# Dense feed-forward: the last body of the loop by token tile with the next stage's transposes in it, and the small projection at the mixer's end

## The edit

In layer 0 the plain projection moves out of the stretch behind the feed-forward to the end of the mixer, with its weights in `proj_w` in place of a ring slot. The last body of the feed-forward is written out: its `down` products are made for token tile 0 first, then for tile 1, and the transposes of tile 0 of `x` stand ahead of the last `down` of tile 1. ScalarE and VectorE do tile 0's squares, residual, weight splits and tile split inside that body. The result of the projection stays in the memory of `hT`, and its second tile is copied elsewhere before layer 1 writes there.

```diff
# ring plan: the projection's weights no longer take a slot
-        if layer % 2 == 0:
-            plan[at] = (layer, "proj")
-            at += 1
# SyncE, in the loads of the feed-forward
+            def load_plain(layer):
+
+                sp.wait_ge(unit_ready, UNITS * (layer + 1))
+                sp.dma_start(proj_w, ple_w_proj[layer].rearrange("(k p) c -> p k c", p=P)).then_inc(proj_in, 16)
...
                         if isinstance(body, int):
                             sp.wait_ge(*released(LOOPS[0] - RING + n))
...
+                        if isinstance(body, int) and n == 2:
+                            load_plain(0)
                         dst = ring[:, ring_slot(n), :].rearrange("p (k c) -> p k c", k=NK if j < 2 else 2)
                         sp.dma_start(dst, ffn_views[j][2 * body + i]).then_inc(slot_in[ring_slot(n)], 16)
# TensorE, the last body
                 if more == "end":
-                    down(-1, last=True)
+
+                    gate_up(0)
+                    down(-1)
+                    for j in range(FF_BLOCKS - 1):
+                        gate_up(j + 1)
+                        down(j, tiles=(0,), done=ffn.first_tile_done)
+                    down(FF_BLOCKS - 1, tiles=(0,), done=ffn.first_tile_done, last=True)
+                    for j in range(FF_BLOCKS - 1):
+                        down(j, tiles=(1,))
+                    pe.wait_ge(x_done, X_COUNT(0, 1, 0))
+                    turn_split_tile(0, "xt", x, 0)
+                    down(FF_BLOCKS - 1, tiles=(1,), last=True)
                     return
# TensorE, the mixer's end
+                if layer % 2 == 0:
+                    side_turn(layer)
                 for t in range(NT):
                     pe.wait_ge(xn_done, 2 * NT * layer + NT + t + 1)
                     if layer % 2 == 0:
                         pe.wait_ge(x_done, X_COUNT(layer, 0, t))
                         turn_split_tile(layer, "fpre", xn, t)
+                        if t == 0:
+                            emptied(layer, "pt")
+                            pe.wait_ge(proj_in, 16 * (layer + 1))
+                            for tt, half in ((0, 0), (0, 1), (1, 0)):
+                                plain_product(layer, tt, half)
+                        else:
+                            plain_product(layer, 1, 1)
...
-                    with pe.Fori(1, FF_BODIES) as body:
+                    with pe.Fori(1, FF_BODIES - 1) as body:
                         feed_forward(body, more="go on")
-                    feed_forward(FF_BODIES, more="end")
+                    feed_forward(FF_BODIES - 1, more="end")
...
                 if layer % 2 == 0:
-                    plain_turn(layer)
-                    for t in range(NT):
-                        for half in range(2):
-                            plain_product(layer, t, half)
                     ple_products(layer)
# ScalarE, behind the mixer and in the last body
+                if layer % 2 == 0:
+                    plain_part(layer, halved, 0, 1)
+                    plain_part(layer, halved, 1, 0)
...
                 if layer % 2 == 0:
+                    plain_part(layer, halved, 1, 1)
                     silus(0)
...
                     silus(FF_BODIES - 1, last=True)
+                    act.wait_ge(ffn.first_tile_done, FF_BLOCKS)
+                    square((layer, "fpost", 0), acc(0).rearrange("p b c -> p (b c)"), junk)
+                    weight_his(layer, "ple", 0)
+                    weight_his(layer, "ple", 1)
+                    tile_his(layer, "xt", 0)
                     act.wait_ge(ffn.down_done, N_FFN_BLOCKS)
-                    for t in range(NT):
-                        square((layer, "fpost", t), acc(t).rearrange("p b c -> p (b c)"), junk)
+                    square((layer, "fpost", 1), acc(1).rearrange("p b c -> p (b c)"), junk)
+                    copy(halved_1, halved[:, 1, :]).then_inc(second_half_moved, 1)
...
                 if layer % 2 == 0:
-                    plain_turned(layer)
-                    weight_his(layer, "ple", 0)
-                    for t in range(NT):
-                        for half in range(2):
-                            plain_part(layer, halved, t, half)
-                        if t == 0:
-                            weight_his(layer, "ple", 1)
-                    tile_his(layer, "xt", 0)
                     weight_his(layer, "ple", 2)
# VectorE, the mixer's end and the last body
                     dve.wait_ge(mix_done, NT * layer + t + 1)
+                    if t == 1 and layer % 2 == 0:
+                        n = USE[(layer, "pt")]
+                        dve.wait_ge(ex_ready, n + 1)
+                        v.tensor_copy(pleT, ps[:, n % EXCHANGE, :].rearrange("p (k s) -> p k s", k=2)).then_inc(ex_done, 1)
                     residual(layer, "post", 1, t, flat(t), post_tmp[:, t, :])
                     if t == 1 and layer % 2 == 0:
                         tile_los(layer, "fpre", 0)
+                        n = USE[(layer, "proj", 0, 0)]
+                        dve.wait_ge(ex_ready, n + 1)
+                        v.tensor_scalar(halved[:, 0, 0:512], ps[:, n % EXCHANGE, :], 0.5, None, ALU.mult).then_inc(ex_done, 1)
                     normed(layer, "fpre", 2, t)
...
                     hiddens(FF_BODIES - 1, last=True)
+                    dve.wait_ge(ffn.first_tile_done, FF_BLOCKS)
+                    residual(layer, "fpost", 3, 0, flat(0), ple_tmp[:, 0, :])
+                    weight_los(layer, "ple", 0)
+                    tile_los(layer, "xt", 0)
+                    weight_los(layer, "ple", 1)
                     dve.wait_ge(ffn.down_done, N_FFN_BLOCKS)
-                    for t in range(NT):
-                        residual(layer, "fpost", 3, t, flat(t), post_tmp[:, t, :])
+                    residual(layer, "fpost", 3, 1, flat(1), post_tmp[:, 1, :])
```

More of the change, by code:

```diff
@@ L293, in __init__ @@
         self.down_hi, self.down_split = sem("ff_down_hi_ready"), sem("ff_down_split")
-        self.down_done = sem("ff_down_done")
+        self.down_done, self.first_tile_done = sem("ff_down_done"), sem("ff_down_first_tile_done")
 class ExpertPass:
@@ L481, in trunk @@
         up_gate_hi_w = rounded("up_gate_hi_w", 0, [P, 4, SLOT])
-        halved = work[:, 0:2048].rearrange("p (t d) -> p t d", t=NT)
         ple_tmp = work[:, 2048:4096].rearrange("p (t d) -> p t d", t=NT)
@@ L505, in trunk @@
         pleT = take(2 * SEQ).rearrange("p (k s) -> p k s", k=2)
-        halved_moe = hT[:, :, :].rearrange("p k s -> p (k s)").rearrange("p (t d) -> p t d", t=NT)
+        halved = hT[:, :, :].rearrange("p k s -> p (k s)").rearrange("p (t d) -> p t d", t=NT)
+        halved_1 = work[:, 25088:26112]
         first_part = p_sb.rearrange("p t c -> p (t c)")
@@ L582, in trunk @@
         dve_step, pool_step = sem("vector_step"), sem("pool_step")
+        second_half_moved = sem("second_plain_tile_moved")
         proj_in, rows_zero, rows_zeroed = sem("proj_weights_loaded"), sem("zero_row_ready"), sem("token_rows_zeroed")
@@ L617, in weight_place @@
         def weight_place(layer, kind, i):
-            if kind == "ple" and layer % 2:
+            if kind == "ple":
                 return weight_hi_w[:, i - 1, :] if i else ple_hi_0[:, :]
@@ L664, in released @@
                 return mix_done, NT * (layer + 1)
-            if kind == "proj":
-                return ex_ready, USE[(layer, "proj", NT - 1, 1)] + 1
             return ple_done, NT * (layer + 1)
@@ L696, in load @@
                         src = w_out[layer].rearrange("(i k p) c -> i p k c", p=P, k=2)[r[0]]
-                    elif kind == "proj":
-                        src = ple_w_proj[layer].rearrange("(k p) c -> p k c", p=P)
                     else:
@@ L765, in all_expert_loads @@
                     if j == 1 and run is main_pass:
-                        sp.wait_ge(unit_ready, UNITS * DEPTH)
-                        sp.dma_start(proj_w, ple_w_proj[1].rearrange("(k p) c -> p k c", p=P)).then_inc(proj_in, 16)
+                        load_plain(1)
                 chunk(1, 0, 1, None)
@@ L825, in _ @@
                 if layer % 2 == 0:
-                    for pos in range(WHERE[(layer, "proj")], WHERE[(layer, "ple", 3)] + 1):
-                        load(pos)
+                    for i in range(4):
+                        load(WHERE[(layer, "ple", i)])
             sp.wait_ge(stored, 32 * NT)
@@ L1073, in gate_up, with down @@
                     m.then_inc(ffn.gu_ready, 1)
-                def down(j, first=False, last=False):
+                def down(j, first=False, last=False, tiles=range(NT), done=ffn.down_done):
                     pe.wait_ge(ffn.hidden_ready, block0 + j + 1)
@@ L1079, in down @@
                     jj = j % 4
-                    down_product(acc, range(NT), jj, first, last).then_inc(ffn.down_done, 1)
+                    down_product(acc, tiles, jj, first, last).then_inc(done, 1)
                 if more == "end":
```

(36 more changed lines are left out.)

## The computation

```python
# two layers; SEQ 256, D_MODEL 1024, D_FF 4096, PLE_DIM 256, all float32
for i in range(DEPTH):
    x = x + rms_norm(token_mixers(rms_norm(x, mix_pre_g[i]), ...), mix_post_g[i])   # ends in merged @ w_out
    h = rms_norm(x, ffn_pre_g[i])
    if i % 2 == 0:
        f = (silu(h @ wg) * (h @ wu)) @ wd                    # dense, layer 0
    else:
        f = moe_swiglu(h, ...)                                # top 2 of 8 experts, layer 1
    x = x + rms_norm(f, ffn_post_g[i])
    gate = sigmoid(x @ ple_w_gate[i])                         # 1024 x 1024
    e = (p[i] @ ple_w_proj[i]) * gate                         # 256 -> 1024, does not depend on x
    x = x + rms_norm(e, ple_post_g[i])
```

## The kernel as it stood

| | |
|---|---|
| median of 3 runs | 1985.1 us (1984.61 to 1997.78) |
| profiled execution, its own time | 1992.27 us |
| its span | 1990.1 us |
| busy PE / DVE / ACT | 1888.5 (95%) / 1424.2 (72%) / 1156.4 (58%) us |
| mean granted TensorE clock | 0.98 |
| chain that ended last | PE 72%, DMA 9%, DVE 6%, ACT 5%, issue 5% |

### One profiled run, no edit

One profiled execution on the slowest core, in us unless ns is written; L12 is line 12 of the kernel. 1 busy time (PEld: TensorE's weight loads), 2 busy tenths in 40 slices (PEclk: granted clock), 3 DMA queues, 4 the chain that ended last, 5 costly groups with the idle time before them and its releaser, 6 DMA issues.

```text
span 1990.1 us, 27976 instructions
## 1 busy us (share of the span) xinstructions
PE 1888.5 (95%) x10496; PEld 1608.9 (81%) x10496; DVE 1424.2 (72%) x1515; ACT 1156.4 (58%) x1170; POOL 80.7 (4%) x130
## 2 busy tenths in 40 slices
PE   6899998999998899999899999999999999999996
PEld 5788887999986788887788787778878888788775
DVE  3568665555545557765688888878888888888784
ACT  4455453333324455554577777767777777777662
POOL 2101002000001100001000000000000000000200
PEclk9999998999999999999999999999999999999998
DMA  9447545555534533335799999999999999999980
GB/s 301 153 145 230 166 154 191 190 190 190 190 137 183 190 117 119 125 128 195 288 369 364 378 368 382 360 332 385 369 381 375 366 381 361 390 373 365 369 329 23
DMA packets 259206, 527.49 MB, mean 265 GB/s; under 512 B 9040, under 2 KB 91120, under 8 KB 259008
## 3 DMA queue, kind: packets, MB, share of 16 engines
q1 hardware_dynamic: 250656, 497.65, 70.5%
q0 software_dynamic: 6320, 21.02, 3.1%
q10 hardware_dynamic: 2160, 7.87, 1.0%
HBM read 510.78 MB, written 15.73 MB: 265 GB/s over the span
## 4 chain that ended last, share of the span: by engine, by line
PE 72%; DMA 9%; DVE 6%; ACT 5%; issue 5%; SPq 1%; POOL 0%; ACTq 0%; DVEq 0%; POOLq 0%
PE ps L1158 21%; PE ps L1101 14%; PE ps L1071 9%; PE ps L1339 8%; DMA ring<-in_moe_w_down_dram 6%; PE ps L996 5%; PE ps L1281 4%; ACT down_hi_w L1551 3%; PE ps L1345 3%; PE ps L974 2%; DMA ring<-in_moe_w_gate_dram 2%; PE ps L1130 2%; DMA ring<-in_w_in_dram 1%; PE ps L1046 1%; PE ps L1325 1%
## 5 line engine op out<-in xcount | busy, mean ns | idle before, releaser
L2075 DVE TENSOR_TENSOR ring_lo<-ring,up_gate_hi_w 128x2048 fp32r<-128x2048 f32 x224 | 507.3, 2290 | 116.6 <-ACT up_gate_hi_w L1548 116.4
L1548 ACT CAST up_gate_hi_w<-ring 128x2048 fp32r<-128x2048 f32 x224 | 424.9, 1914 | 115.6 <-DMA ring<-in_moe_w_gate_dram 93.9
L1158 PE MATMUL ps<-up_gate_hi_w,tokens_hi 128*128 128x512 f32 x896 | 356.7, 398 | 1.4 <-DVE ring_lo L2075 1.4
L1158 PE MATMUL ps<-up_gate_hi_w,tokens_lo 128*128 128x512 f32 x896 | 350.9, 392 | 0.0
L1158 PE MATMUL ps<-ring_lo,tokens_hi 128*128 128x512 f32 x896 | 350.9, 392 | 0.0
L2080 DVE TENSOR_TENSOR down_lo_w<-ring,down_hi_w 128x2048 fp32r<-128x2048 f32 x112 | 256.3, 2289 | 41.9 <-ACT down_hi_w L1551 41.7
L1551 ACT CAST down_hi_w<-ring 128x2048 fp32r<-128x2048 f32 x112 | 213.7, 1914 | 71.8 <-DMA ring<-in_moe_w_down_dram 67.1
L1158 PEld LDWEIGHTS ps<-up_gate_hi_w,tokens_lo 128*128 128x128 f32 x896 | 169.5, 189 | 36.4
L1158 PEld LDWEIGHTS ps<-up_gate_hi_w,tokens_hi 128*128 128x128 f32 x896 | 169.4, 189 | 35.9 <-issue 1.8
L1158 PEld LDWEIGHTS ps<-ring_lo,tokens_hi 128*128 128x128 f32 x896 | 169.7, 189 | 33.8
L1101 PE MATMUL ps<-down_hi_w,hidden_hi 128*128 128x512 f32 x576 | 181.1, 396 | 2.3 <-DVE hidden_lo L2091 2.1
(11 more groups left out here) (260 smaller groups left out, 3313.9 us busy)
## 6 DMA issues: line engine op xcount, KB each, us to landing
ring<-in_moe_w_gate_dram SPq DMA_DIRECT2D x112, 1024.0 KB, 5.3
ring<-in_moe_w_up_dram SPq DMA_DIRECT2D x112, 1024.0 KB, 5.7
ring<-in_moe_w_down_dram SPq DMA_DIRECT2D x112, 1024.0 KB, 8.8
ring<-in_w_in_dram SPq DMA_DIRECT2D x58, 1024.0 KB, 5.7
ring<-in_ffn_w_up_dram SPq DMA_DIRECT2D x16, 1024.0 KB, 5.5
ring<-in_ffn_w_gate_dram SPq DMA_DIRECT2D x16, 1024.0 KB, 8.0
ring<-in_ffn_w_down_dram SPq DMA_DIRECT2D x16, 1024.0 KB, 9.8
expert_slot_rows<-work POOLq DMA_DIRECT2D x17, 512.0 KB, 4.4
```

The source lines that it names most:

```text
L1158: m = mm(bank, xs[:, 4 * half + k, :], w[:, k, :], start=(half == k == n == 0), stop=(half == 1 and k == 3 and n == 2))
L1548: copy(up_gate_hi_w[:, j, :], ring[:, slot, :]).then_inc(run.up_gate_hi, 1)
L2075: v.tensor_tensor(ring_lo[:, slot, :], ring[:, slot, :], up_gate_hi_w[:, j, :], ALU.subtract)\
```

## On the chip

The edit hardly moved the run time (-0.37%).

The changed kernel takes 1981.3 us (median of 20 runs) against 1987.8 us of the kernel before (median of 20 runs). The ratio is 0.9963 with a 95% interval of 0.995 to 0.9976, so it is 7.4 us faster (4.8 to 9.9); the two medians alone differ by 6.5 us. The profiled execution has a span of 1980.8 us (1990.1 before) and a mean granted clock of 0.983.

What follows compares the result with a forecast made beforehand. TensorE was taken to bound the dense feed-forward and the gate products, with a 14.2 us hole between them. 10.3 us gained there and 2.1 us lost at the mixer's end gave 8.2 us less: 1977 us, range 1971 to 1984.

Steps and rivals of the forecast that it cites:

- the hole behind the feed-forward: Between last down product and first gate product: TensorE's 14.2 us hole becomes about 3.9 us, 10.3 us gained.
- the mixer's end: Before the feed-forward: projection weights land at about 312.7, three products end at 316.8, tile 1's transposes follow; 2.1 us lost.
- The wait for the hidden block: Behind the feed-forward: 0.4 us for the last hidden block, covered by one tile's product only.
- the transposes: Behind the feed-forward: tile 0's transposes stay on TensorE, 2.0 us.
- The last wait: Before the first gate product: remaining wait for the gate weights' own split, estimated at 1.5 us.
- the split of tile 0: Behind the feed-forward: tile 0's split of 1.4 us, nearly covered by the last down block.
- The gate weights: Behind the feed-forward: asked for only when the last gate_up is done, 5.4 us to land, then their own split.
- way to the other side: Projection weights land several us later, feed-forward starts 6 us late, gate weights late as well; then 1988 us.
- The mis-sized term: At the mixer's end: one projection product takes 5.41 / 4 = 1.35 us, three stand ahead of tile 1's transposes.
- The later stages are unchanged: Behind the hole: later stages start earlier by the 8.2 us sum and are themselves unchanged.

## Looking back

### Why the prediction was right in its sum, and which of its steps were not

The prediction was 1977 us from 1985.1, a gain of 8.2 us; measured were 1981.3 from 1987.8, 7.4 us. In the traces the hole behind the feed-forward gave 11.3 us and the feed-forward ahead of it 1.4, the mixer's end cost 5.35 and the gate products 0.6, in all 6.7 us gained. Forecast were 10.3 us for the hole and 2.1 lost at the mixer's end. So the mechanism held, but that the totals lie so close is partly luck: a loss put 3.3 us too low was made up by a hole that shrank 1 us more and a clock that the prediction did not have.

**Main cause: the last feed-forward body written tile by tile.** It lets squares, residual, weight splits and transposes of token tile 0 run under tile 1's down products. The run that shows it has the projection at the mixer's end too, but the last body as before: it was 3.4 us slower than the kernel before (0.2 to 6.6), the changed kernel 7.4 us faster (4.8 to 9.9). From the feed-forward's start to the first gate product the one takes 284.1 us, the other 275.4, and the gate products 25.1 against 23.5: about 10 us for the body by tile. The body by tile with the projection left behind the feed-forward was not run, so how much of this needs the move is open.

**The hole: forecast 14.2 down to 3.9 us; about right.** It became 2.9 us. The wait for the hidden block was 0.33 us (forecast 0.4), and the transposes took about 0.9 us in place of 2.0, as TensorE came to them at full clock. The last wait was 1.71 us against an estimate of 1.5, but it was another wait than the forecast one, and the close number is luck. The prediction had the split of tile 0 nearly covered and TensorE waiting for the gate weights and their own split. The gate weights' first part was ready in time; a second part landed at 595.9 us, 7.2 us after it was asked for (forecast 5.4), ScalarE cast it ahead of tile 0, which it took up at 597.73, and the wait was for tile 0's split behind that. Taking the projection out of the hole is worth little by itself: with it moved and the body as before, the hole was still 11.9 us, only 2.3 us less although products of 8.8 us had gone from it, since VectorE's chain of residuals and splits stood right behind it as the next limit.

**The mixer's end: forecast 2.1 us lost, measured 5.35 us (16.08 less 10.73).** The mechanism was right: the load of the projection's weights stood behind a wait for a slot of w_out, and the weights landed 5.3 us after the mixer's last product (forecast 5.4). The prediction's way to the other side, weights landing several us late, did not come about. The mis-sized term is the product, put at 5.41 / 4 = 1.35 us. The row of the chain of waits said x8, and the projection has 16 such instructions, four to a product: 5.41 us were two products. Before the change all four took 8.83 us, as TensorE's timeline there shows:

```profile
594.71 8.83 PE L1242 MATMUL ps<-ring,work 128*128 128x512 f32 x16 [2.39 <-ACT work L1657]
```

After it, the three products ahead of tile 1's transposes took 8.11 us, 2.7 us each, 4.1 us more than forecast; the transposes behind them took 0.9 us in place of 2.0, and the fourth product, 1.72 us, stood where a wait of 1.4 had been. Together that is the 3.3 us by which the forecast was short. The wait for the weights cost twice: the granted clock over these three products was 0.66. With the load issued before that wait instead of behind it, the same three took 5.42 us at a clock of 1.00, the mixer's end 10.1 us, and the kernel was 12.3 us faster than before (8.6 to 15.9) in place of 7.4 (4.8 to 9.9). So the position of one load cost the change about 6 us in the trace (16.1 less 10.1). The Trainium skill, "DMA: Bandwidth & Descriptors", in its rules for kernel authors, says to issue a DMA early and wait on its semaphore late; the runs agree, with those 6 us for a load asked for at 287.7 us in place of 308.2.

**What the prediction left out: the clock at the feed-forward's start.** Before, TensorE came from a wait of 6.5 us and a few transposes, and had a granted clock of 0.53 in the first 4 us; in the changed kernel it came from the projection and had 1.00. In the kernel with only the projection moved, which starts the feed-forward at 1.00 too and has the same products in it as before, the feed-forward up to its last down product takes 595.12 - 322.97 = 272.15 us against 591.90 - 318.03 = 273.87 us before: 1.7 us back. This paid part of the 5.35 us. The Trainium skill, "TensorE: Matmul & The Clock Gate", section "What's actually happening", says that the array's clock is gated by how busy the engine has been, at 1.2 or 2.4 GHz; the trace agrees, 19 instructions against 34 in 4 us.

**"The later stages are unchanged": not quite.** The gate products themselves took 23.5 us in place of 22.9, most of it at one place: from the start of tile 1's transposes to the next gate product it took 1.28 us in place of 0.80, as the low part of a gate weight was ready only at 606.49, VectorE having done tile 1's residual ahead of it.

```profile
604.28 2.21 DVE ring_lo L1925
606.49 0.04 issue
606.54 16.64 PE ps L996 x72
```

Layer 1 up to its experts gave more back, and its cause stays open. From the end of the gate products to the first product of the experts it took 950.92 - 629.05 = 321.9 us before and 947.76 - 623.18 = 324.6 us in the changed kernel. At its start the first 24 instructions of the input projection took 8.5 us in place of 7.1, at a lower clock, in the table by stretch of before and of the changed kernel:

```profile
629.00:652.00 23.00, 17.44 (x80) 14.31 (x79) 11.29 (x10) 9.50 (x13) 3.61 (x6) 0.93 0.70 249
```

```profile
623.20:646.20 23.00, 17.44 (x72) 13.94 (x71) 10.20 (x10) 9.50 (x13) 3.61 (x6) 0.85 0.65 224
```

Another 1.2 us lies right ahead of the experts, where the same 32 instructions took longer (before, then changed):

```profile
945.45 5.47 PE ps L1121 x32
```

```profile
941.06 6.70 PE ps L1132 x32
```

All three kernels that make the projection at the mixer's end have this longer stretch (324.6 us; with the body as before 324.8; with the load asked for early 324.7), and the kernel without the projection has not (322.1 us). With the load asked for early it does not lie in these 32 instructions, which took 5.47 us there as before. One profile of each does not show whether this belongs to the move or to the executions. If it belongs to the move, 2.7 us of the gain go there.

### What to carry to other kernels

Two tiles that share a last reduction step can be finished one after the other, so that the first tile's epilogue runs under the second tile's products: here that is worth about 10 us, with the small projection out of the way. Work moved into a stretch where an engine waits is free only if its operands are there when the wait begins: see behind which waits, in the issuing queue's own order, its load stands. And the count of a row in the chain of waits is the count on the chain, not that of the whole operation; take the cost of an operation from its group or its timeline.

### What the runs showed of the hardware

Useful work put into a wait can cost nothing where it stands and raise the clock of what follows. From the mixer's last product to the end of the gate products the kernel with the projection in the mixer's idle time took 10.1 + 275.4 + 23.5 = 309.0 us, the one with no projection 10.7 + 277.4 + 23.5 = 311.6 us; the first came to the feed-forward with a granted clock of 1.00, the second with 0.50. That the whole program is shorter for it is not shown: up to the experts of layer 1 both took about 633.7 us.

The expert stage of layer 1, whose code is the same in all kernels, differs from profile to profile by nearly as much as the change is worth. The table by stretch over it, in the kernel before, the changed one, the one with the early load and the one without projection:

```profile
951.00:1942.00 991.00, 965.89 (x4313) 786.99 (x4312) 835.61 (x473) 707.13 (x472) 11.40 (x5) 0.99 0.99 365
```

```profile
947.50:1932.00 984.50, 961.64 (x4315) 784.38 (x4314) 836.22 (x473) 707.75 (x472) 10.75 (x5) 0.99 0.99 367
```

```profile
941.80:1933.00 991.20, 964.21 (x4315) 784.83 (x4314) 837.12 (x473) 708.54 (x472) 11.69 (x6) 0.99 0.99 365
```

```profile
940.50:1925.00 984.50, 965.06 (x4317) 786.50 (x4315) 835.43 (x473) 706.65 (x472) 11.64 (x6) 0.99 0.99 367
```

The DMA share is 0.99 in all, and the same work took about 991 us twice and 984.5 us twice, at 365 and 367 GB/s; with only the projection moved it was 988.7 us from the first product of the experts to the last. So the difference of two spans, 1990.1 - 1980.8 = 9.3 us, is not the gain of the change: 6.5 us of it arose in this stage. That the kernel without projection was timed 16.1 us faster, with 10.2 us less from the mixer's end to the end of the gate products, may have the same source, or come of its other output, which the router of layer 1 reads; it rests on 4 runs, and its cause stays open.
